# Moving every second 2 MB weight transfer (tiles 10 to 187) from SyncE's queue to ScalarE's

## The diff under test

From tile 10 on, every second pair (tiles 10 and 11, 14 and 15, ... 186 and 187: 45 transfers) is left out of SyncE's list and issued by ScalarE, at the head of the step that lies eight tiles ahead of the pair, behind the same wait for TensorE. The destinations, sources, sizes and semaphores of the transfers stay as they were. SyncE keeps the other pairs, `mem_rows`, `x_rest` and all from tile 188 on.

```diff
+        ACT_LOADS = 188
...
+        def by_act(t):
+
+            return RAW <= t < ACT_LOADS and t // 2 % 2 == 1
...
             for t in issued(2, X_AFTER):
+                if by_act(t):
+                    continue
                 load(t)
             sp.dma_start(x_rest[:, :, :], x_rest_t).then_inc(s_rest, 16)
             for t in issued(X_AFTER, TILES):
+                if by_act(t):
+                    continue
                 load(t)
...
             def steps(t):
+                n = t + RAW - 2
+                if by_act(n) and paired(n) and n % 2 == 0:
+                    act.wait_ge(s_mm, UNITS * (n + 2 - RAW))
+                    dst = raw[:, n % RAW:n % RAW + 2, :].rearrange("p t n -> p (t n)")
+                    act.dma_start(dst, stream[n // 2, :, 0:2 * UNITS * UC]).then_inc(s_raw[n % RAW], 16)
                 if t == MEM_TR:
```

## What the kernel has to compute

```python
xn = rmsnorm(x, norm_g); memn = rmsnorm(mem, mem_norm_g)
(s_u, s_z, c_h, c_b, c_c, c_z, a_q, a_k, a_v, a_z, m_q, m_z) = split(xn @ w_in)
y_ssm  = ssm_branch(s_u, ..., w_glu) * silu(s_z)        # state space scan, then h @ w_glu
y_conv = conv_branch(c_h, c_b, c_c, conv_w) * silu(c_z)
y_att  = swa_branch(a_q, a_k, a_v, ...) * silu(a_z)     # windowed attention
y_mem  = mem_branch(m_q, memn, w_mem_kv, ...) * silu(m_z)
merged = 0
for bi, yb in enumerate((y_ssm, y_conv, y_att, y_mem)):
    gate = sigmoid(xn @ w_merge[bi] + b_merge[bi])
    merged = merged + gate * (yb @ w_branch[bi])
out = x + merged @ w_out
```

## Where the time went without the edit

| what | value |
|---|---|
| time, median of 3 (lowest to highest) | 687.38 us (686.46 to 687.59) |
| profiled execution: its own time, span of the slowest core (core 2) | 686.66 us, 684.8 us |
| spans of the 8 cores | 681.7 to 684.8 us |
| busy: PE, DVE, ACT, POOL | 607.5, 127.1, 78.4, 147.8 us |
| moved by DMA in core 2 | 229.30 MB, mean 335 GB/s |
| SyncE's queue q1, ScalarE's queue q10 | 226.95 MB (97.2% of the span), 1.91 MB (0.9%) |
| TensorE waiting for the stream at L606 | 41.0 us in 18 waits, the longest 4.8 us |

### One profiled run, no edit

One profiled execution on the slowest core, in us unless ns is written; L12 is line 12 of the kernel. 1 busy time (PEld: TensorE's weight loads), 2 busy tenths in 40 slices (PEclk: granted clock), 3 DMA queues, 4 the chain that ended last, 5 costly groups with the idle time before them and its releaser, 6 DMA issues.

```text
span 684.8 us, 6924 instructions; the slowest of 8 cores (681.7 to 684.8 us)
## 1 busy us (share of the span) xinstructions
PE 607.5 (89%) x3030; PEld 238.0 (35%) x3030; DVE 127.1 (19%) x194; ACT 78.4 (11%) x139; POOL 147.8 (22%) x200
## 2 busy tenths in 40 slices
PE   1799979999999999999989999999977699965786
PEld 0233323333333344433433554434422333321233
DVE  3010003050073000000000000022079381200010
ACT  1022002000201152000002222202100000100000
POOL 4203030000295010060000111039657451000000
PEclk9899998898899899999999999999999899999999
DMA  8999999999999999999999999999999999999995
GB/s 258 337 341 340 332 342 342 344 337 342 342 336 340 343 341 343 342 334 341 342 348 334 339 342 344 337 342 346 346 342 345 343 337 331 344 347 343 345 346 180
DMA packets 17870, 229.30 MB, mean 335 GB/s; under 512 B 2432, under 2 KB 2720, under 8 KB 3376
## 3 DMA queue, kind: packets, MB, share of 16 engines
q1 hardware_dynamic: 16848, 226.95, 97.2%
q10 hardware_dynamic: 992, 1.91, 0.9%
HBM read 228.58 MB, written 0.27 MB: 334 GB/s over the span
## 4 chain that ended last, share of the span: by engine, by line
PE 68%; DMA 25%; DVE 3%; POOL 2%; issue 1%; SPq 1%; ACT 0%; POOLq 0%; DVEq 0%
PE acc L606 32%; DMA raw<-in_stream 21%; PE acc L640 17%; PE acc L619 4%; DMA raw<-in_w_out 4%; PE acc L623 2%; DVE own_w L1318 2%; PE side L749 2%; PE side L712 2%; PE acc L613 1%; PE side L740 1%; PE acc L836 1%; POOL own_z L1536 0%; POOL own_t L1537 0%; PE acc L598 0%
## 5 line engine op out<-in xcount | busy, mean ns | idle before, releaser
L606 PE MATMUL acc<-raw,xs_prm 128*64 128x512 f32 x960 | 236.2, 630 | 20.2 <-DMA raw<-in_stream 13.2
L606 PEld LDWEIGHTS acc<-raw,xs_prm 128*64 128x64 f32 x960 | 65.1, 142 | 157.8 <-issue 133.2
L640 PE MATMUL acc<-raw,m_cols 128*128 128x512 f32 x128 | 62.9, 637 | 2.0 <-DMA raw<-in_stream 2.0
L640 PE MATMUL acc<-raw,x_own 128*128 128x512 f32 x96 | 49.5, 612 | 0.0
L640 PEld LDWEIGHTS acc<-raw,m_cols 128*128 128x128 f32 x128 | 24.3, 201 | 39.0 <-issue 38.0
L640 PE MATMUL acc<-raw,x_lo 128*128 128x512 f32 x64 | 36.3, 651 | 0.0
L1436 POOL TENSOR_TENSOR tab<-decay,cosines 128x512 f32<-128x512 f32 x4 | 5.1, 1267 | 135.0 <-PE side L740 91.9
L619 PE MATMUL acc<-raw,xs_prm 128*64 128x512 f32 x128 | 31.9, 608 | 0.0
L430 POOL TENSOR_SCALAR stat<-stat 128x2 f32<-128x2 f32 (+2 forms) x5 | 1.0, 196 | 134.9 <-DVE stat L1232 82.8
L1318 DVE TENSOR_TENSOR_SCAN own_w<-ssm_par,own_z 128x64 f32<-128x64 f32 x64 | 26.7, 498 | 2.6 <-POOL own_z L1517 2.6
L640 PEld LDWEIGHTS acc<-raw,x_own 128*128 128x128 f32 x96 | 18.3, 197 | 23.1 <-issue 22.9
(11 more groups left out here) (286 smaller groups left out, 527.2 us busy)
## 6 DMA issues: line engine op xcount, KB each, us to landing
raw<-in_stream SPq DMA_DIRECT2D x101, 2048.0 KB, 23.1
raw<-in_w_out SPq DMA_DIRECT2D x7, 1024.0 KB, 25.5
raw<-in_stream SPq DMA_DIRECT2D x2, 1024.0 KB, 10.7
mem_rows<-in_mem SPq DMA_DIRECT2D x1, 2048.0 KB, 18.2
x_rest<-in_x_rest_t SPq DMA_DIRECT2D x1, 1536.0 KB, 29.0
bc<-in_ssm_bc ACTq DMA_DIRECT2D x1, 1024.0 KB, 14.2
raw<-in_w_out SPq DMA_DIRECT2D x2, 512.0 KB, 24.7
xs_prm<-in_x_own_t SPq DMA_DIRECT2D x1, 697.0 KB, 5.6
```

What stands on the lines that cost most here:

```text
L606: last = pe.matmul(acc[half[h], g.banks[0], :], y[:, i, :], w[h], start=first, stop=final and not g.gate)
L640: last = pe.matmul(acc[:, b, :], a, w[k], start=kt == 0, stop=kt == g.kts - 1)
```

## On the chip

Change in run time: +1.7%.

| | before | after |
|---|---|---|
| time, median of 6 (lowest to highest) | 687.10 us (686.02 to 687.92) | 699.51 us (695.56 to 703.38) |
| span of the slowest core in the profiled execution | 684.8 us | 701.3 us |
| spans of the 8 cores | 681.7 to 684.8 us | 689.9 to 701.3 us |

The medians of all six differ by 12.4 us. The ratio is 1.017 (95% interval 1.0129 to 1.0212); it leaves out the execution of 703.38 us, in which the cores of one die were over 1% slower than the others at a lower clock. The forecast was 687.9 us, 679 to 696. Every core is slower, and the cores now differ by 11 us instead of 3.

A forecast was written before the change was run, and what follows sets the result against it. The prediction took the DMA engines, always busy at 340 GB/s, to bound the kernel: 0 us from the rate plus 0 to 2 us from late issues, likeliest +0.5, gave 687.9 us, 8 times in 10 between 679 and 696.

The forecast's parts named there:

- The change moves no byte, and two queues share one rate: DMA engines, whole stream: 229 MB keep their time at 340 GB/s with a second queue; 0 us from the rate.
- a way to a faster kernel: Two queues' packets hide gaps: rate over 570 us rises 1.5%, giving 679 us; chance 0.27 for faster by over 0.2%.
- About four transfers are in flight, two on each queue; a late issue leaves the engines work for some 12 us: Stream queues: 2 MB transfers land after 23.1 us at 6.1 us each, so late issues have some 12 us of cover.
- ScalarE's long waits end near their own step, 0 to 2 us: ScalarE's queue: transfers wait behind its work, such as the 15.23 us for VectorE's statistics; cost 0 to 2 us.
- `bc` lands later, and the stall is absorbed: `bc` behind up to two loads: 14.2 us become about 30; beyond GpSimd's 12.78 us slack, 3 to 4 us absorbed.
- Buffered tiles absorb a stall of TensorE: TensorE behind `bc`: the 3 to 4 us stall left after GpSimd's slack is absorbed by the buffered tiles.

## Afterwards

### Why the prediction was wrong

**The main cause.** The change made TensorE late twice before 155 us: by a wait of about 10 us for a tile that landed out of order, and by a wait of 5 us for ScalarE's held-back squares of `x_rest`. Together they were more than the transfers in flight could bridge. The DMA engines, which bound the kernel, then ran short of free places: in the slowest core their rate fell from 342 to 240 GB/s between 160 and 180 us, and time that they lose there is not made up. Three kernels show that it takes both waits.

- With the first eight transfers alone on ScalarE's queue there is only the late landing (11.2 us of waiting). The ratio is 1.0013 (0.9954 to 1.0071), and cores with a granted clock of 0.945 or more took 683.7 us against 683.1 us.
- With ScalarE's 45 waits alone and no transfer moved there is only the wait for the squares (4.8 us). The ratio is 1.0012 (0.9928 to 1.0096), and these cores took 683.2 us against 683.1 us.
- With nine transfers, the ninth of which brings its wait right ahead of the squares, both are there. These cores took 689.1 us against 683.2 us, as much as with all 45 transfers (688.7 us on the same chip).

So on these cores the first nine transfers make the whole 6 us, and the other 36 add nothing to it. Those later ones are not free by themselves: 37 of them without the first eight cost 1.5 us. A wait also costs more than its length. In the kernel with nine transfers TensorE's granted clock was about 0.50 (1.2 GHz) from 112 to 124 us, around the end of the first wait, and 0.50 again from 152 to 158 us, behind the second. With eight transfers only the first of these two stretches is there, and the same matmuls behind the second wait took 7.8 us instead of 5.2.

**"The change moves no byte, and two queues share one rate": right.** From 428 to 456 us the rate is 341 to 343 GB/s with two queues, 340 with one. The forecast kept open a way to a faster kernel, in which two large transfers in turn hide gaps and the rate rises by 1.5%, to 345 GB/s. No row stood behind that figure, and the rate did not come. By the page "DMA: Bandwidth & Descriptors" of the Trainium skill, section "Queues, rings and completion order", each DMA engine takes turns, packet by packet, between the queues that have work for it. The trace agrees: from 86 to 104 us, with 32-byte packets on one of the queues, the two handled 439 and 405 packets, but 0.60 and 5.50 MB.

**"About four transfers are in flight, two on each queue; a late issue leaves the engines work for some 12 us": this is the step that failed.** It counted how much is in flight and not in what order it lands, and its sum had no term for TensorE running late, as it took any stall of TensorE for absorbed: what it put at 0 to 2 us measured 12.4 us, and 6 us on cores with a high clock. On one queue the stream landed in the order of use. With two, each took about half of the engines whatever was needed first (52.6 and 47.7% from 200 to 240 us), and the queues did not hold the same work. Tile 10, issued at 19.6 us on ScalarE's empty queue, landed after 17.7 us, at 37 us, ahead of tiles 4, 6 and 8, which had been issued by 5 us. Tile 26 stood behind two stores of 6 KB in 32-byte packets (`line_dram`) on ScalarE's queue and landed after 33.0 us; tile 28 on the other queue after 17.3 us. Neither the small packets nor ScalarE's queue are the cause by themselves. With tiles 26 and 30 given back to SyncE the wait moved to tiles 30 and 32 there (2.6 and 5.9 us), and the kernel still took 1.0104 (1.0050 to 1.0159) times as long as before the change. With these two stores on GpSimd's queue, where they went in 64 packets instead of 416, tile 26 landed after 16.7 us, and TensorE waited 9.7 us for tile 24, which now stood behind the 1.5 MB of `x_rest`.

**"ScalarE's long waits end near their own step, 0 to 2 us": wrong in kind.** The forecast asked whether ScalarE's work would hold up the transfers. The new wait runs the other way: the transfers' waits for TensorE hold up ScalarE's work. The squares of `x_rest` moved from 111 to 147 us and TensorE waited 5.1 us for what comes of them, in every core. With the squares put ahead of two of those waits this wait was gone, and in two cores at full clock the rate from 160 to 200 us was back at 339 to 344 GB/s. But the cores with a clock of 0.945 or more (16 in two sets of executions) took 686.6 to 686.8 us, only 2 us less than with the change as it is, where the account by two waits would give back about 5 (to the 683.7 us of the kernel with the late landing alone). Part of the rest is lost later, from 420 to 440 us (301 and 302 GB/s for 342 and 344), and its cause is open.

**"`bc` lands later, and the stall is absorbed": right in kind, too high in size.** The 1 MB transfer `bc` landed after 19.0 us, not 30, and GpSimd kept 8.1 us of slack behind it.

**"Buffered tiles absorb a stall of TensorE": right up to about 10 us.** Before the change the transfers landed 17.1 us or more after their issue (median 23.1), so the engines had at least that much work ahead. A lag of about 10 us, at 147 us into the kernel, was bridged without loss. One of 14 to 16 us, at 152 to 155 us, was not; with the clock at 0.50 behind the second wait it grew by 2.6 us more (core 5, nine transfers). The whole 17 us are not to be had: with one 2 MB transfer left in flight (165 to 171 us in the slowest core) the rate was 205 GB/s, so it falls well before the last transfer has landed. The lines give the shortest, median and longest landing, for SyncE's issues before, and for ScalarE's after:

```profile
DMA to landing us min/median/max: 17.1/23.1/40.4
```

```profile
DMA to landing us min/median/max: 9.5/17.6/33.0
```

**What is not settled.** On cores with a high clock the change costs 6 us; the measured 12.4 us are the slowest core's. In the profiled execution the mean clock of that core was 0.81 from 120 to 160 us, against 0.87 in the slowest core before, and it lost another 8 us between 240 and 360 us, at a clock of 0.93 against 1.00 from 240 to 320 us. The other cores point the same way. From 240 to 320 us cores 0 to 3 had clocks of 0.93 to 0.95 and moved 315 to 323 GB/s, while cores 4 to 7, at 1.00, moved 341 to 344. Two of the former, cores 2 and 3, had hardly had the late landing (waits of 1.3 and 1.5 us), moved 303 and 327 GB/s from 160 to 180 us, and still took 696.3 and 693.5 us. So the two early waits explain about half of the loss; the rest stands in stretches of lower clock.

A low clock is enough for such a loss by itself. In the kernel with the waits alone and no transfer moved, core 6 was held at 0.81 from 340 us on, and from 420 to 440 us it moved 229 GB/s with TensorE busy all the time; core 4, at 1.00, moved 342. On two chips of which cores were held at 0.81 for 100 us and more the change cost more. On one of them the cores in pairs below 0.945 took 694.7 us with the kernel before, 709.7 with nine transfers, 713.0 with all 45, and 708.6 with all 45 and the squares put ahead (ratio of that whole kernel 1.0215, 1.0157 to 1.0273). Whether the longer waits brought the low clock about, or the chip did, no run here separates.

### What to carry to other kernels

A stream that is used in order belongs in one queue: a second queue adds no rate once the DMA engines are full, and it breaks the order of landing as soon as the queues hold unequal work (a large one-off transfer, a few hundred tiny packets, an empty queue at the start). Before an engine that also computes is given the issue of transfers, look for work that it does ahead of time now; a wait put into its program turns that lead into a stall of whoever reads the result. And where two engines are both near their limit, add up all small lags, and the slower clock behind a wait (0.50 for 6 us here), ahead of the stretch in which the slower one sets the pace: each may be free by itself and their sum may not be.

### What the runs showed of the hardware

- With one 2 MB transfer in flight the engines moved 205 GB/s (changed kernel, slowest core, 165 to 171 us). From 200 to 240 us the landings took about 16 us at 339 GB/s; by these figures 2.6 transfers were in flight (an estimate), and that was enough for the full rate.
- Two transfers of 6 KB each, in packets of 32 bytes, took 25 to 33 us to land on a queue behind a 2 MB transfer, and the 2 MB transfer behind them 33 us instead of 17.
- From GpSimd's queue the same two transfers went in 64 packets instead of 416 and landed in 10.0 us beside the two full queues.
- Behind a wait of 5 us TensorE's granted clock was 0.50 from 152 to 158 us (nine transfers, core 5), and the same matmuls took 7.8 us instead of the 5.2 us of the kernel in which it had not waited.
- The granted clock differs between pairs of cores of one chip, and of one die. In one execution, with TensorE busy for 79.6 us or more of the 80 from 160 to 240 us, it was 1.00 (2.4 GHz) on cores 4 and 5 and 0.81 on the six others. There the matmuls of 512 columns took 698 ns instead of 592 throughout.
